# Split order of the expert weights: two low-part computations cut into column halves, one transpose moved

**Profiler page.** One profiled execution on the slowest core, in us unless ns is written; L12 is line 12 of the kernel. 1 busy time (PEld: TensorE's weight loads), 2 busy tenths in 40 slices (PEclk: granted clock), 3 DMA queues, 4 the chain that ended last, 5 costly groups with the idle time before them and its releaser, 6 DMA issues. The chain is left out here.

```text
span 3131.2 us, 39247 instructions
## 1 busy us (share of the span) xinstructions
PE 2594.7 (83%) x12942; PEld 1877.8 (60%) x12943; DVE 1728.5 (55%) x1877; ACT 1183.3 (38%) x1546; POOL 945.0 (30%) x736
## 2 busy tenths in 40 slices
PE   2599838889589889946999999999999859988872
PEld 1379726657378788835455445445455448887772
DVE  6488865545575665552345345345345453556676
ACT  0421133341365554532134144144133333555663
POOL 0132059963032222230044044044035001232333
PEclk9899969999699999965999999999999879999996
DMA  9411013350475666550211211111111043557676
GB/s 396 152 40 44 10 37 107 119 178 30 175 281 209 239 263 241 201 215 19 93 27 54 67 27 54 47 39 50 55 37 27 34 179 137 214 197 298 262 291 226
DMA packets 96046, 420.66 MB, mean 134 GB/s; under 512 B 10560, under 2 KB 27456, under 8 KB 67808
## 3 DMA queue, kind: packets, MB, share of 16 engines
q1 hardware_dynamic: 77088, 343.17, 30.4%
q0 software_dynamic: 18880, 76.55, 6.8%
HBM read 379.19 MB, written 48.89 MB: 137 GB/s over the span
## 5 line engine op out<-in xcount | busy, mean ns | idle before, releaser
L194 PE MATMUL ps<-w_low,x_high 128*128 128x256 f32 x1504 | 439.2, 292 | 18.9 <-DVE x_low L835 17.9
L195 PE MATMUL ps<-w_high,x_low 128*128 128x256 f32 x1504 | 429.2, 285 | 0.0
L196 PE MATMUL ps<-w_high,x_high 128*128 128x256 f32 x1504 | 428.7, 285 | 0.0
L825 DVE TENSOR_TENSOR w_low<-w_raw,w_high 128x2048 fp32r<-128x2048 f32 x160 | 407.8, 2576 | 26.0 <-ACT w_high L771 24.3
L771 ACT CAST w_high<-w_raw 128x2048 fp32r<-128x2048 f32 x184 | 347.9, 1907 | 128.5 <-DMA w_raw<-in_experts 127.6
L1879 PE MATMUL ps<-work 128*128 128x512 f32 x768 | 335.5, 595 | 13.0 <-DMA work<-in_ssm_xbc 9.4
L2018 POOL TENSOR_SCALAR work<-work,small 128x256 f32<-128x256 f32 x128 | 167.2, 1306 | 496.9 <-DMA work<-acs_rows 264.3
L194 PEld LDWEIGHTS ps<-w_low,x_high 128*128 128x128 f32 x1504 | 291.8, 194 | 36.7 <-issue 31.4
L195 PEld LDWEIGHTS ps<-w_high,x_low 128*128 128x128 f32 x1504 | 292.2, 194 | 0.4
L196 PEld LDWEIGHTS ps<-w_high,x_high 128*128 128x128 f32 x1504 | 292.0, 194 | 0.0
L1879 PEld LDWEIGHTS ps<-work 128*128 128x128 f32 x768 | 144.8, 191 | 189.4 <-issue 179.6
(11 more groups left out here) (401 smaller groups left out, 5202.4 us busy)
## 6 DMA issues: line engine op xcount, KB each, us to landing
w_raw<-in_experts SPq DMA_DIRECT2D x192, 1024.0 KB, 6.1
work<-in_ada_w SPq DMA_DIRECT2D x6, 4096.0 KB, 18.8
work<-in_ada_w SPq DMA_DIRECT2D x96, 256.0 KB, 2.7
yrows<-work POOLq DMA_DIRECT2D x47, 512.0 KB, 3.0
work<-acs_rows SPq DMA_DIRECT2D x16, 1024.0 KB, 8.6
work<-in_ssm_xbc SPq DMA_DIRECT2D x24, 512.0 KB, 3.6
work<-in_hy_in SPq DMA_DIRECT2D x10, 1024.0 KB, 4.8
hrows<-work SPq DMA_DIRECT2D x4, 2048.0 KB, 6.9
```

Source lines behind the costliest of these rows:

```text
L194: nc.tensor.matmul(out_, lh, rl, start=start, stop=False)
L195: nc.tensor.matmul(out_, ll, rh, start=False, stop=False)
L196: return nc.tensor.matmul(out_, lh, rh, start=False, stop=stop)
L825: nc.vector.tensor_tensor(wlo[:, q], raw[:, slot[q]], whi[:, q].bitcast(f32), ALU.subtract).then_inc(lo_done, 1)
```

**Old kernel.**

| | before |
|---|---|
| median of 3 runs | 3141.37 us (3130.53 to 3143.41) |
| profiled execution, its own time | 3132.95 us |
| its span | 3131.2 us |
| TensorE busy | 2594.7 us (83%) |
| VectorE busy | 1728.5 us (55%) |
| ScalarE busy | 1183.3 us (38%) |
| GpSimd busy | 945.0 us (30%) |
| mean granted TensorE clock | 0.928 |
| 850 to 1330 us (experts of layer 0): TensorE, VectorE, ScalarE busy | 431.22, 289.06, 259.02 us |
| 2600 to 3080 us (experts of layer 1): TensorE, VectorE, ScalarE busy | 425.50, 296.44, 262.70 us |
| DMA share in these two stretches | 0.64, 0.63 |

**Reference program.**

```python
def expert_block(args):
    xc, e = args
    return (jax.nn.silu(xc @ w_gate[e]) * (xc @ w_up[e])) @ w_down[e]

ys = lax.map(expert_block, (xs, chunk_e))
y_pair = jnp.zeros((n_pairs, d), ys.dtype).at[slot_pair].set(ys.reshape(n_slots, d), mode='drop')
y = jnp.einsum('tk,tkd->td', w, y_pair.reshape(t, TOP_K, d).astype(jnp.float32))
```

**Patch.** In the first chunk of an expert, VectorE makes the low parts of pieces 4 and 5 in two halves each, by the output columns (0 to 511 and 512 to 1023 of both row groups), where it made them whole. The two halves of piece 4 stand on the two sides of the low part of the intermediate's first half (`a_lo(j, 0)`), those of piece 5 on the two sides of `a_lo(j, 1)`. TensorE waits for the half that each down product reads. Its transposes of the intermediate's first half, which stood in the middle of the product with piece 3, stand ahead of it. The count of low parts per expert goes from 5 to 7, and the waits of the DMA queue on a raw slot count both halves.

```diff
-            NV = NP - 1
+            NV = 7
...
-                def wait_lo(eng, e, q):
+                def wait_lo(eng, e, q, col=1):
                     if q == 0:
                         eng.wait_ge(lo_pool, e + 1)
+                    elif q < 4:
+                        eng.wait_ge(lo_done, e * NV + q)
                     else:
-                        eng.wait_ge(lo_done, e * NV + q)
+                        eng.wait_ge(lo_done, e * NV + 4 + 2 * (q - 4) + col)
...
                         hidden(j, e, 2, gd[1])
-                        hidden(j, e, 3, ud[1], range(KD // 2))
                         transpose_hidden(j, 0)
-                        hidden(j, e, 3, ud[1], range(KD // 2, KD))
+                        hidden(j, e, 3, ud[1])
                         pe.wait_ge(alo_ready, j * 2 + 1)
-                        wait_lo(pe, e, 4)
+                        wait_lo(pe, e, 4, 0)
                         pe.wait_ge(y_act, j + 1)
                         pe.wait_ge(y_dve, j + 1)
                         down(e, 0, 0)
                         transpose_hidden(j, 1)
                         transpose_rows(j + 1)
+                        wait_lo(pe, e, 4, 1)
                         down(e, 0, 1)
                         pe.wait_ge(alo_ready, j * 2 + 2)
-                        wait_lo(pe, e, 5)
+                        wait_lo(pe, e, 5, 0)
                         down(e, 1, 0)
+                        wait_lo(pe, e, 5, 1)
                         down(e, 1, 1).then_inc(d_done, 1)
...
+                    def split_half(e, q, col):
+                        dve.wait_ge(hi_last if q == 5 else hi_done, e + 1 if q == 5 else e * 4 + q)
+                        v_ = lambda t, i: t[:, i].rearrange("p (f n) -> p f n", n=D)[:, :, col * HALF:(col + 1) * HALF]
+                        nc.vector.tensor_tensor(v_(wlo, q), v_(raw, slot[q]), v_(whi, q).bitcast(f32), ALU.subtract).then_inc(lo_done, 1)
...
                         gated(j, 0)
-                        first(lambda: split_lo(e, 4))
+                        first(lambda: split_half(e, 4, 0))
                         a_lo(j, 0)
+                        first(lambda: split_half(e, 4, 1))
                         gated(j, 1)
-                        first(lambda: split_lo(e, 5))
+                        first(lambda: split_half(e, 5, 0))
                         a_lo(j, 1)
+                        first(lambda: split_half(e, 5, 1))
                         h_part(j + 1)
                         x_lo(j + 1)
```

More of the change, by code:

```diff
@@ L818, in _ @@
                 def _(dve):
+                    def split_half(e, q, col):
+                        dve.wait_ge(hi_last if q == 5 else hi_done, e + 1 if q == 5 else e * 4 + q)
+                        v_ = lambda t, i: t[:, i].rearrange("p (f n) -> p f n", n=D)[:, :, col * HALF:(col + 1) * HALF]
+                        nc.vector.tensor_tensor(v_(wlo, q), v_(raw, slot[q]), v_(whi, q).bitcast(f32), ALU.subtract).then_inc(lo_done, 1)
                     def split_lo(e, q):
[L821 to L824, removed]
+                        dve.wait_ge(hi_done, e * 4 + q)
                         nc.vector.tensor_tensor(wlo[:, q], raw[:, slot[q]], whi[:, q].bitcast(f32), ALU.subtract).then_inc(lo_done, 1)
```

**Estimate beforehand.** TensorE was taken to set the pace in the experts, with short waits on VectorE. A gain of 19 us, less 4 us and some for loads, made net 8 us less: 3133 us, range 3110 to 3162.

**Effect.** Slower: a run takes 2.0% more time than it did.

| | before | after |
|---|---|---|
| median, 4 runs each | 3138.47 us | 3198.60 us (3191.05 to 3208.17) |
| ratio to before, 95% interval | | 1.0196 (1.0158 to 1.0233) |
| profiled execution: its time, its span | 3132.95, 3131.2 us | 3194.97, 3193.3 us |
| TensorE, VectorE busy | 2594.7, 1728.5 us | 2610.6, 1753.6 us |
| mean granted TensorE clock | 0.928 | 0.915 |

What follows compares the result with a forecast made beforehand.

Steps and rivals of the forecast that it cites:

- the down products' wait for the low part of the intermediate: TensorE's wait in the experts that the change aims at, 69.0 us in all over 47 chunks; 2.38 us in the chunk shown.
- the transposes of the intermediate's first half: In first chunks, their wait on TensorE grows to about 1.8 us, as the half product that covered 1.43 us comes behind.
- A split of 4.50 us in place of 2.28: VectorE's whole split of piece 5 in the chunk shown; with halves, the low part comes over 2 us sooner.
- The slowed splits: Slow VectorE splits in first chunks, about 21: 160 times the mean's excess of 0.30 us, by 2.2 each.
- what survives: Gain per chunk with a slow split: 0.9 us of TensorE's 1.7, since x_low ends behind all four halves; 19 us altogether.
- The first chunks without a slowed split: The other 11 first chunks: later transposes and x_low leave a loss of about 0.4 us, 4 us in all.
- loads that come no sooner: Loads in the experts take some of the rest of the gain; no size of its own, net 8 us less.
- The forecast's way to a slower kernel: Transposes wait near 2 us in 32 first chunks, clock falls behind: 1.2 us each, 38 us, 3171 us; slower 0.20.

**Why the prediction was wrong.**

The forecast was 3133 us in a range of 3110 to 3162, with 0.27 for faster; measured were 3198.6 us, ratio 1.0196. The main cause: the second half of each split now stands behind the low part of the intermediate, a step for which VectorE has to wait on ScalarE and TensorE. The splits of an expert therefore end later (1.5 us in experts of one chunk, 1.9 in those of several, counted from the silu), and their end frees the raw slots and starts the next chunk's `x_low`, TensorE's next input. With both halves ahead of the low part, and nothing else changed, the ratio was 1.0058: that order alone is 1.4 of the 2.0%.

The chunk looked at below is one of the 18 that are first and last of their expert: 1004.6 to 1029.1 us in the kernel before, 1016.7 to 1041.6 us in the changed one.

- The forecast said that the down products' wait for the low part of the intermediate would go: right. It fell from 69.0 to 3.4 us.
- The forecast said that the transposes of the intermediate's first half, which lose the half product that covered them, would wait about 1.8 us: right where the loads came in time (1.75 us in the chunk looked at), though those of 11 of the 32 first chunks waited 3.6 us or more. This alone was nearly harmless, as forecast: with the transposes moved and nothing else, the ratio was 1.0023.
- A split of 4.50 us in place of 2.28 was priced as a split slowed by 2.2 us, of which half would fall behind the low part. This was misread. The split stood still until GpSimd's split ended (1022.00) and then took its 2.16 us. After the change the second half of piece 4, which would run in 1.21 us, is issued just behind GpSimd's start and takes 5.11 us, with the second gated product behind it. Above their undisturbed 2.284 and 1.215 us, VectorE's splits lost 42 us before (407.8 less 160 times 2.284) and 70 us after (225.5 less 128 times 1.215). The slowed splits were put at 21 from their mean; the trace has 18, one in each expert of one chunk.
- The failing step of the sum is "what survives", put at 0.9 us gained in each chunk with a slowed split, because TensorE would end the chunk 1.7 us sooner. It took the end of the next chunk's `x_low` as unchanged, though it stands behind all four halves. From the first transposes to the end of `x_low` it was 12.70 us before and 13.99 us after, in the mean of the 18 chunks. So a gain of 0.9 us was a loss of 1.63 us there.
- The first chunks without a slowed split were put at 11 (the trace has 14) and at a loss of 0.4 us each. With the transposes moved alone it was 0.42 us, in the 12 that have other chunks behind them; with the halves behind the low parts as well it was 1.94 us. This term was too small by about 1.5 us a chunk.
- The late release of the raw slots was named ("loads that come no sooner") but had no term. With the change the DMA engines stood nearly idle for 6 us in the chunk looked at (share 0.11 and 0.02), and the next expert's piece 4 came late. With half the columns of two of six loads left out in both kernels, the gap between them fell from 60 to 37 us in the medians and from 54 to 39 us in the experts of the profiled executions: the loads carry 15 to 23 us.
- The forecast's way to a slower kernel was that the granted clock falls behind transposes that wait near 2 us, to 3171 us. Behind the wait of 1.75 us in the chunk looked at it did not (granted 1.00 from 1027.5 to 1030.5). Behind the long waits that late loads made it fell: granted 0.50 from 1054.8 to 1057.8, after 3.98 us of waiting. The kernel before had such stretches too, one of them in the same chunk: granted 0.50 from 1025.5 to 1028.9, after the down products' wait of 2.38 us, which the change removes. The clock is a part of the loss and not its main cause: TensorE's busy time in the experts grew by 6 us, and with both halves ahead of the low part the mean granted clock there was also 0.96, at a ratio of 1.0058.

What stays open: how the loss inside the chunk divides between `x_low` and the second gated product; where the 0.0035 goes that cutting the splits in two cost even in the old order; and what besides the splits' end makes a load late. With the halves kept and the transposes put back, the splits of the 18 chunks ended as late as with the change (11.50 us after the silu), but only 5 first chunks started their silu over 11 us after their start. With piece 4 whole again they ended at 10.38 us, and 17 did.

**What to carry to other kernels.**

In an engine that works in order, filler work ahead of a step that must wait for others costs little as long as it fits into that wait (here a ratio of 1.0058); the same work behind that step does not (1.0196). Before moving work off the front of a chain, ask what waits for the end of the filler: here it was buffers, and through them the loads of the next round. A row that takes twice its usual time has to be read beside the other engine's row: if its end lies about one normal duration behind that engine's end, it was probably blocked, and a shorter instruction at that place can take as long (here 5.11 us for a half split, 4.50 us for a whole one).

**What the runs showed of the hardware.**

- VectorE's subtraction of two operands in SBUF and GpSimd's do not slow each other down but exclude each other: a half split of 1.21 us took 5.11 us, ending 1.08 us after GpSimd's instruction of 4.59 us, and 18 such halves took 5.07 to 5.13 us. GpSimd's own took 4.95 us, not 4.58, where VectorE's split was under way at its start. VectorE's subtraction with one operand in PSUM ran beside it unhindered (0.42 us at 1017.47 in the kernel before, within GpSimd's 1017.05 to 1022.00). The Trainium skill, SBUF — State Buffer, section "Who interferes with whom", has this as its rule: the two share one pair of ports, an exclusive lock; a VectorE instruction with two SBUF inputs contends with a GpSimd instruction that reads SBUF, one with a single SBUF input does not (outside the modes that use two ports), and issue order decides who blocks. The traces agree: 5.11 us for the half split where GpSimd was first, 4.95 us for GpSimd's where VectorE was, and 0.42 us for the subtraction that reads one operand from SBUF.
- TensorE's clock: in the kernel with the change the granted clock was 1.00 from 1048 until the transposes at 1054.43, for which TensorE had waited 3.98 us, then 0.50 (of its two levels the lower, 1.2 GHz), and 1.00 again from 1058. The matmuls of 256 columns followed each other by 0.21 us, and by 0.12 us afterwards. Windows from the trace after, columns as above:

```profile
1048.00:1054.40 6.40, 2.45 (x21) 2.25 (x19) 1.67 (x3) 2.46 (x3) 0.00 (x0) 1.00 0.85 340
1054.80:1057.80 3.00, 3.00 (x16) 3.00 (x15) 2.26 (x3) 2.21 (x2) 0.00 (x0) 0.50 0.71 298
1058.00:1061.00 3.00, 3.00 (x22) 2.69 (x21) 1.56 (x2) 0.09 (x1) 0.00 (x0) 1.00 0.72 289
```

In the kernel before, the row that answers to it in the chunk of the earlier trace rows is this, behind the down products' wait of 2.38 us that ended at 1024.62:

```profile
1025.50:1028.70 3.20, 3.20 (x9) 2.50 (x8) 1.48 (x2) 2.84 (x2) 0.00 (x0) 0.50 0.92 340
```

In the changed kernel the product with piece 3 behind the long wait thus took some 1.5 us longer: from the first transposes to the first down product it was 4.67 us in this chunk, and 3.14 in the one before it.
